# Small scan products later inside the projection passes, and seven low parts spread over VectorE's other work

**Trace summary.** The page is one execution under the profiler, slowest core; times in us unless marked ns, Lnnn a source line. Parts: engine busy times, 40 slices in busy tenths (PEclk is TensorE's granted clock), DMA queues, the critical chain, the costliest instruction groups (busy, mean ns, idle before and its releaser), DMA issues.

```text
span 727.1 us, 10707 instructions
## 1 busy us (share of the span) xinstructions
PE 681.2 (94%) x3850; PEld 467.0 (64%) x3850; DVE 392.7 (54%) x850; ACT 292.3 (40%) x659; POOL 148.9 (20%) x178
## 2 busy tenths in 40 slices
PE   8999999999999999999989999989999978887984
PEld 7878888777777888766656788877434323332542
DVE  6865778778879647777787654471222211121221
ACT  5934533564554636655665433221212111121200
POOL 2300010123312120012342142010132331122331
PEclk9999999999999999999999999989999989999998
DMA  8333345416346243290020069699999999999993
GB/s 295 101 106 116 98 152 162 132 70 174 112 121 170 63 146 117 78 356 1 30 88 1 3 226 421 257 368 355 409 420 415 404 411 402 420 419 414 416 397 109
DMA packets 61160, 162.78 MB, mean 224 GB/s; under 512 B 14184, under 2 KB 25604, under 8 KB 49840
## 3 DMA queue, kind: packets, MB, share of 16 engines
q1 hardware_dynamic: 49120, 144.64, 53.3%
q0 software_dynamic: 6880, 9.02, 4.2%
q10 hardware_dynamic: 5104, 8.39, 3.1%
HBM read 157.67 MB, written 20.28 MB: 245 GB/s over the span
## 4 chain that ended last, share of the span: by engine, by line
PE 31%; SPq 18%; DMA 3%; DVE 2%; issue 2%; ACT 1%; POOL 0%; POOLq 0%; DVEq 0%; ACTq 0%
SPq L401 6%; SPq L435 6%; SPq L449 5%; PE bank L1779 4%; PE bank L1373 4%; PE bank L1375 4%; PE bank L1374 4%; PE bank L1601 3%; DMA s_dn<-in_w_expert_down_dram 3%; PE bank L1808 3%; PE bank L1586 3%; PE bank L1577 2%; PE bank L1750 2%; SPq L443 1%; PE bank L1644 1%
## 5 line engine op out<-in xcount | busy, mean ns | idle before, releaser
L1779 PE MATMUL bank<-s_gu,s_xgT 128*64 128x512 f32 x352 | 84.7, 637 | 18.2 <-DMA s_gu<-in_w_expert_up_dram 18.2
L281 DVE TENSOR_TENSOR s_wl<-s_raw,s_wh 128x512 fp32r<-128x512 f32 x105 | 91.1, 913 | 11.9 <-ACT s_wh L994 11.5
L994 ACT ACTIVATE s_wh<-s_raw 128x512 fp32r<-128x512 f32 x120 | 72.8, 628 | 41.7 <-DMA s_raw<-in_w_in_dram 17.8
L1373 PE MATMUL bank<-s_wh,s_hTh 128*128 128x512 f32 x192 | 78.7, 410 | 0.0
L1779 PEld LDWEIGHTS bank<-s_gu,s_xgT 128*64 128x64 f32 x352 | 28.8, 146 | 73.2 <-issue 73.2
L1375 PE MATMUL bank<-s_wh,s_hTl 128*128 128x512 f32 x192 | 75.2, 391 | 0.0
L1374 PE MATMUL bank<-s_wl,s_hTh 128*128 128x512 f32 x192 | 74.8, 390 | 0.0
L1289 ACT ACTIVATE s_sg<-bank,s_slot_scale 128x256 f32<-128x256 f32 x16 | 7.6, 475 | 150.6 <-PE bank L1779 115.5
L1808 PE MATMUL bank<-s_dn,s_hidT 128*64 128x512 f32 x256 | 58.7, 599 | 2.0 <-DVE s_hidT L2347 1.6
L2347 DVE COPY s_hidT<-bank 128x256 f32<-128x256 f32 x16 | 6.8, 424 | 96.0 <-PE bank L1788 96.0
L2380 DVE SCALAR_TENSOR_TENSOR s_yrow<-bank,s_slot_scale,s_xg 128x512 f32<-128x512 f32 x30 | 21.2, 747 | 47.1 <-PE bank L1808 47.1
(11 more groups left out here) (307 smaller groups left out, 1402.3 us busy)
## 6 DMA issues: line engine op xcount, KB each, us to landing
s_dn<-in_w_expert_down_dram SPq DMA_DIRECT2D x28, 1024.0 KB, 28.9
s_gu<-in_w_expert_gate_dram SPq DMA_DIRECT2D x26, 1024.0 KB
s_gu<-in_w_expert_up_dram SPq DMA_DIRECT2D x24, 1024.0 KB, 28.8
s_raw<-in_w_in_dram SPq DMA_DIRECT2D x88, 256.0 KB, 4.0
s_raw<-in_w_out_dram SPq DMA_DIRECT2D x32, 256.0 KB, 3.7
s_gu<-in_w_expert_up_dram SPq DMA_DIRECT2D x12, 512.0 KB
s_decay_rows<-decay_rows SPq DMA_DIRECT2D x4, 1024.0 KB, 4.7
s_gu<-in_w_expert_gate_dram SPq DMA_DIRECT2D x8, 512.0 KB
```

The lines of the kernel that those rows point to most:

```text
L281: eng.tensor_tensor(low, full, high.bitcast(F32), ALU.subtract).then_inc(sem(f"{what}_low_{low_engine(what, i)}"), 1)
L994: act.activation(wh[:, i % HL, :], raw[:, i % RAW, :], ACT.Copy).then_inc(sem("w_high"), 1)
L1373: pe.matmul(dst, ah, bh, start=start, stop=False)
L1779: last = pe.matmul(ps[j][r, :].rearrange("p (w f) -> p w f", w=2), m["xgT"][:, j, k, r], gu[:, half, :, k, :], start=(k == 0), stop=(k == ...
```

**Timings so far.**

- measured, median of 3: 728.06 us
- profiled execution: 728.84 us
- its span: 727.1 us
- TensorE matmuls busy: 681.2 us (94%)
- VectorE busy: 392.7 us (54%)
- ScalarE busy: 292.3 us (40%)
- GpSimd busy: 148.9 us (20%)
- low parts by VectorE, 105: 91.1 us
- granted TensorE clock, mean: 0.977

**Computes.**

```python
h = rmsnorm(x, norm_mix_w)                    # x: (1, 512, 1024) f32
proj = h @ w_in                               # z, xBC, dt, q, k, v, f columns
z = proj[..., OFF_Z:OFF_XBC]
xbc = silu(causal_dwconv(proj[..., OFF_XBC:OFF_DT], conv_w, conv_b))
xs, Bm, Cm = split(xbc)                       # 1024, 2*128, 2*128 columns
# ssd_chunked, 4 chunks of 128 rows, 2 groups of 8 heads of 64, 128 states:
CB = einsum('bclgn,bcsgn->bcgls', Cc, Bc)
y_diag = einsum('bcgls,bcgrls,bcsgrp->bclgrp', CB, decay, Xdt)
states = einsum('bclgn,bclgr,bclgrp->bcgrpn', Bc, decay_to_end, Xdt)
h = dec * h + st                              # from chunk to chunk
y_off = einsum('bclgn,bcgrpn,bclgr->bclgrp', Cc, h_in, exp(cum))
y = y_diag + y_off + X * d_skip
y_ssm = rmsnorm(y * silu(z), ssm_norm_w)
q, k = rmsnorm(q heads), rmsnorm(k heads)     # 16 heads of 64
y_att = rmsnorm(forgetting_attention(q, k, v, log_f), att_out_norm_w)
x = x + concatenate([y_ssm, y_att]) @ w_out
x = x + hierarchical_moe(rmsnorm(x, norm_ffn_w), ...)   # 32 experts, 2 per token
```

**Patch.** On TensorE, `cb(0)` moves from the second to the fifth tile of the pass `i == 1`. The first two diagonal products of a chunk move from tiles 1 and 3 (counted from 0) to tiles 2 and 4 of the third pass. The last two stood behind the third pass; they now stand behind tiles 1 and 3 of the fourth. On VectorE, the first of the seven low parts now stands ahead of `y_add(c, 1)`, three behind it, the fifth between the sum and the scaling of the fourth pass, and the sixth and seventh behind the kept state. No instruction is added or left out.

```diff
@@ TensorE
-                    if i == 1 and k == 1:
+                    if i == 1 and k == 4:
                         cb(0)
-                    if i >= 2 and i % 4 == 2 and k in (1, 3):
-                        diag(i // 4, k // 2)
+                    if i >= 2 and i % 4 == 2 and k in (2, 4):
+                        diag(i // 4, k // 2 - 1)
+                    if i >= 2 and i % 4 == 3 and k in (1, 3):
+                        diag(i // 4, 2 + k // 2)
@@
                 if step == 1:
                     if c:
                         y_off(c, 1)
-                    diag(c, 2)
-                    diag(c, 3)
@@ VectorE
             for i in range(16):
+                late = [r for r in slots_after(N_QK + i - 1)[4:] if low_engine("w", r) == "dve"] if i % 4 == 3 else []
                 qk_sum(i)
+                if late:
+                    weight_low(dve, late[0])
                 qk_scale(i)
@@
                 if i % 4 == 2:
+                    soon = [r for r in slots_after(N_QK + i)[:4] if low_engine("w", r) == "dve"]
+                    for r in soon[:1]:
+                        weight_low(dve, r)
                     y_add(c, 1)
+                    for r in soon[1:]:
+                        weight_low(dve, r)
                 if i % 4 == 3 and c < TC - 1:
                     state_keep(c, 0)
                     state_keep(c, 1)
-                lows_after(N_QK + i)
+                for r in late[1:]:
+                    weight_low(dve, r)
+                if i % 4 != 2:
+                    lows_after(N_QK + i)
```

**Effect.**

| | before | after |
|---|---|---|
| median of 5 | 728.53 us | 737.21 us |
| lowest to highest | 727.43 to 728.95 us | 734.48 to 738.25 us |
| profiled execution, its span | 728.84, 727.1 us | 734.48, 732.8 us |
| query and key passes, first to last transposes | 148.28 to 263.90 = 115.6 us | 147.88 to 271.93 = 124.1 us |

The account below looks back on a forecast made before the run. TensorE was taken to set the pace in the query and key passes. Stalls of 6.1 us lost less 2.3 us of waits won gave net +3.8 us on 728.06 us: 731.9 us, range 728.0 to 735.5 us.

Parts of the forecast that it names:

- the four stalls: TensorE waiting for the sixth low part: 2.3 us in chunks 1 and 2, 1.5 in chunk 0, none in chunk 3; 6.1 us.
- the removed waits: TensorE's waits for s_y (0.8 us), scaled queries (0.8) and activated B and C (0.7): most of 2.3 us should go.
- the instruction that would be late: Sixth low part, behind the kept state: ready near 205.3 us, its tile due near 203.0 us in chunk 1.
- the kept state's end in chunk 1: On VectorE: 205.75 us before, less 2.3 us for two low parts, plus 1.0 us of waiting, near 204.5 us.
- The idle time: VectorE waiting about 1 us for the diagonal products, which now come inside the fourth pass.
- the chunk without a kept state: Chunk 3 keeps no state, so no stall was counted there.
- The other side: Low parts out of their crowded run take nearer 0.7 us, the sixth lands in time: 725.8 us; chance of faster 0.15.

Follow-up runs that it names:

- TensorE's part alone: Kernel before with only TensorE's loop of the change (first C-B product and all four diagonal products later), VectorE's program as before: 736.88 us, ratio 1.0117.
- VectorE's part alone: Kernel after with TensorE's loop of before, so only VectorE's new order of low parts stays: 734.86 us, ratio 1.0096.
- the early moves alone: Kernel before with only the first C-B product and each chunk's first two diagonal products later, VectorE's program as before: 729.43 us, ratio 1.0021.

**Why the direction was right and the size was not.**

**Main cause.** Two new placements make VectorE late for TensorE in the passes that carry the scan. The last two diagonal products of a chunk moved from behind the third pass into the fourth, so VectorE idles for them (1.70 us in chunk 1); and the sixth of the seven low parts moved behind the kept state, while the last tile of the next pass needs it. The kernel went from 728.53 to 737.21 us. The stage with the scan grew by 8.4 us, with 7.3 us of it listed as TensorE's waits for low parts. With both placements undone and everything else of the change kept, the kernel took 728.41 us. TensorE's part alone took 736.88 us and VectorE's part alone 734.86 us. Each is enough for most of the loss, and they don't add up (9.0 and 7.0 us alone, 8.7 us together, by the medians). The traces suggest why: while TensorE stalls at one of these points, VectorE catches up for the other. With the idling, but the seven low parts in one run ahead of the kept state as before, TensorE waits for scaled tiles (4.1 us), the kept state (1.3 us) and the part of the incoming state (0.9 us). With both, it waits for low parts (7.3 us), hardly for the scaled tiles (0.5 us) and not for the kept state. The idling costs less when the low parts are divided and the sixth stands ahead of the kept state (732.29 us) than when all seven stand in one run (736.88 us). The prediction had 3.8 us more; it was 8.7 us: the four stalls came to 8.3 us instead of 6.1 us, and the 2.3 us that the removed waits should give back were worth nothing.

**Right: the instruction that would be late.** The prediction named the sixth low part behind the kept state, read by the last tile of the next pass. With that one low part ahead of the kept state the kernel took 732.29 us, and the waits for low parts fell from 7.3 to 1.7 us.

**Wrong in size: the kept state's end in chunk 1.** It was put at 204.5 us, 1.3 us earlier than before, for a stall of 2.3 us. It came at 207.05 us, 1.3 us later than before, and TensorE's wait was 3.23 us (3.67 us on its weight load), though its own pass began 1.2 us later (199.08 against 197.89 us). Three terms were off.
- Each low part moved back was counted at 1.17 us, the mean of a run of seven in 8.21 us. That mean holds the time in which VectorE stood still beside GpSimd, which doesn't move away with the low parts. The three left in front took 5.76 us, and four fewer in the run saved 2.45 us, 0.61 us each. So two low parts behind the kept state save about 1.2 us, not 2.3 us. With GpSimd's gating product cut to 64 columns (0.70 us instead of 2.73 us), and its second product then coming behind them, the same three took 2.02 us.
- The idle time was put at 1 us. It was 1.70 us for the diagonal products and 0.40 us for a high part; 0.61 us of idling ahead of the scaling in the fourth pass, now filled by the fifth low part, came back.
- VectorE came to this point later: its scaling of the third pass ended at 191.78 us, against 190.91 us before. TensorE was itself 0.57 us later there (transposes at 188.66 against 188.09 us), from the loss in chunk 0. The rest goes with the first two diagonal products, which stand one tile later: in this chunk VectorE waits 1.03 us for one of them before its next product.

The Trainium skill, "SBUF — State Buffer", section "Who interferes with whom", states that a VectorE instruction with two SBUF inputs contends with a GpSimd instruction that reads SBUF. The low part has two such inputs (raw and high), and the trace agrees: 0.61 us each in a run with GpSimd idle, 5.76 us for three beside two GpSimd products.

**Wrong: the chunk without a kept state loses nothing.** Chunk 3 lost 0.8 us (5.93 to 6.75 us), 0.34 us of it as a wait for a low part. With the diagonal products back behind the third pass and the low parts still divided it lost 0.3 us, so some 0.5 us of it goes with the idling. Chunk 0, put at 1.5 us, lost 1.8 us. The interval behind each chunk's fourth pass grew by 1.8, 3.7, 2.0 and 0.8 us, 8.3 us in all, where 6.1 us was predicted.

**Wrong: 2.3 us of removed waits are won.** The waits for the sum into y (0.8 us) and for the activated B and C (0.7 us) did go, and the one for the scaled queries fell from 0.8 to 0.5 us. But the intervals of the stage other than those four together grew by 0.2 us: four of them became 1.0 us shorter in all, and the fourth passes of chunks 1 and 3 took that back. Those became 0.6 us longer each (8.0 to 8.7 and 8.6 us from transposes to transposes). With the early moves alone they were 0.2 us longer, with a wait of 0.2 us for VectorE ahead of the part of the incoming state. The other 0.4 us came with the last two diagonal products inside the pass, in two groups instead of one. In the stage, the time in which TensorE waited for nothing that the profile shows ("issue") ahead of the weight loads of diagonal products went from 1.8 to 4.4 us. With the early moves alone, and VectorE's program as before, the kernel took 729.43 us, 0.2% more than before, and the wait for the sum into y was 1.5 us. That whole term of the sum was worth nothing.

**The other side** supposed that low parts outside the crowded run would take 0.7 us, so that the sixth would come in time, for 725.8 us. The price was right for a low part outside the run (0.67 us for the fifth, between the sum and the scaling), but the time lost beside GpSimd stayed ahead of the sixth. Even with both bad placements undone the time was 728.41 us, so there was no such gain to have.

**What to carry to other kernels.**

When one engine's program runs in fixed order and is nearly as full as the pace-setter's, place each of its results by the consumer that needs it soonest, and put nothing in front of it that waits for a product the other engine has just been given later. Price a moved instruction by its duration with the sharing engine idle, and leave the time lost beside that engine where it is: it stays with whatever stands there. Two delays on one chain need not add up (here 9.0 and 7.0 us alone, 8.7 us together), so test each alone and both undone before saying which one costs the time.

**What was not expected of the hardware.**

Three VectorE subtractions with two SBUF inputs took 5.76 us beside two GpSimd products of 2.73 and 2.10 us, and 2.02 us when the first of those was 0.70 us long and the second came later. Two rows of the kernel after, a run of six with GpSimd idle and the run of three in chunk 2, beside one GpSimd product of 2.73 us:

```profile
135.23 3.69 DVE L281 TENSOR_TENSOR s_wl<-s_raw,s_wh 128x512 fp32r<-128x512 f32 x6
...
231.42 4.05 DVE L281 TENSOR_TENSOR s_wl<-s_raw,s_wh 128x512 fp32r<-128x512 f32 x3
```

The first gives 0.61 us for one. The loss in chunk 1, 3.9 us over 3 x 0.61 us, is the same in the kernel before, with seven subtractions in the run (8.21 us against 7 x 0.61 = 4.3 us). In chunk 2 it is 2.2 us for three, and 2.2 us for the seven of the kernel before (6.50 us). It depends on GpSimd's work in that place, not on the number of subtractions.

Sixteen small matmul records in two groups of eight inside a pass, instead of one group ahead of its tiles, went with a pass that was 0.4 us longer in chunks 1 and 3 (8.25 to 8.63 us and 8.29 to 8.66 us, between the kernel with the early moves alone and the one with all of TensorE's part). In chunk 2 it was 1.0 us longer, 0.6 us of it in a longer wait ahead of the part of the incoming state.
